# The order at the even layer's turns, stacked odd-layer values, and the softmax scaling on VectorE

## Chip, cores and metric

The kernel runs on all eight cores of one Trainium2 chip. Each core computes 64 of the 512 tokens' outputs by itself; there is no exchange between cores. The metric is the device time of the slowest core in microseconds (us). Before the change the median of three runs is 464.52 us (464.02 to 464.58).

## What is computed

Two residual layers with a SwiGLU network behind each, then a final norm, all in float32, on 512 tokens of width 1024:

```
even layer: z = rmsnorm(h) @ w_in
            mixer A: latent attention, 8 heads, softmax over all 512 keys
            mixer B: dilated attention, 8 heads, with rotary embedding
            h += concat(o_a, o_b) @ w_out ;  h += swiglu(rmsnorm(h))
odd layer:  q, k, v = rmsnorm(h) @ w_qkv
            mixer C: neighbourhood attention, 16 heads,
                     s = q k^T / 8 + bias ; p = softmax(s) ; o = p v
            h += o @ w_out ;  h += swiglu(rmsnorm(h))
out = rmsnorm(h)
```

A core holds its 64 own tokens and the 120 columns of neighbours that the odd layer's windows reach: W = 184 tokens. The even layer's network (u0, d0) is computed for all 184, the odd layer's queries, output product (oo) and network (u1, d1) for the 64 own tokens (NQ) alone.

## The kernel before, in words

Weights come in chunks of 512 KB (128 x 1024 float32; smaller in the first phases). A list of slots, `_slots`, is the program: each slot names a phase and the number of a chunk, or None. All engines walk the same list, and a step that belongs to a tile or a pair runs a fixed number of slots behind it (`tile_at(s, lag)`, `pair_at(s, lag)`). So the order of the work on each engine is fixed by hand, and each engine executes strictly in that order; a wait blocks everything behind it on its engine.

Most products are made exact enough by splitting. ScalarE (ACT) copies a raw chunk to a rounded high part (`split`, L892), VectorE (DVE) subtracts to get the low part (`low`, L1171), and TensorE (PE) multiplies high by high, high by low and low by high. `product` (L509 to L511) does it with three matmuls of 512 columns. `pair_product` (L516, L517) does it for the 184 tokens with two matmuls of 368 and 184 columns. Other products are plain float32, which PE does in two passes (two records per matmul).

The even layer's attention has 24 tiles of 128 queries by 512 keys, three to a head pair, in the order A0 A1 B0 A2 B1 A3 B2 B3. Per tile: `scores` (L561 to L569, lag 0), `minima` (DVE, lag 0), `exps` (ACT, lag 1), `denominators` (reciprocal, DVE, lag 1), `normalise` (GpSimd, called POOL in the profile, L1525, lag 1: probabilities times the reciprocal sum), `turn` (PE transposes, L577, lag 3), a copy of the turned tile (`turned`, ACT or DVE, lag 3), and per head pair `outputs` (L596, lag 4) and the copies to `o` (lag 5). Between them stand the projections: phase A (`keys_a` on ACT copies its keys to kA, `queries_a` on DVE), and B (`swapped` on ACT copies rotary halves to sw; POOL multiplies them by the sine table, L1578 and L1581; DVE adds, L1231 and L1247). The output projection eo (L757) fills the last tiles' slots; its last chunk needs the last head pair. POOL walks the slots in order too: the multiplication of sw in slot s stands ahead of the tile's normalisation in slot s + 1.

At the turn to the network the residual is added, xb0 is written and split, and the norm's root is taken by ACT (`root`, with a table load) and inverted by DVE.

In the odd layer the phase c has three chunks per pair of heads: keys (`pair_product`, then `keys_low`, `keys_c`), queries (own tokens only, L796, then `query_rows`, `turn_queries` L604, `queries_c`), and values. The values are computed with head columns on the partitions and tokens in the columns, summed from two halves (`values_low` on ACT, `values_c` on DVE), scaled by the token's norm, turned by PE (L619) and copied. Then `scores_c` (L610), `minima_c`, `exps_c`, `normalise` on POOL, `turn_c` (L626), `turned_c`, `outputs_c` (L639), `heads_c`. The norm's sum (`residual_norm`, L539) stands after the second chunk of c.

All weight transfers are issued by SyncE (SP, `load`, L481) in the order of the chunks. SBUF is cut in regions of chunk-sized places (NEAR 5, EARLY 12, LATE 9, RING1 and RING2 4 each, LAST 3, MIDDLE 4, TOP 2). A chunk's place is planned by `_places`: the place that comes free first. SP waits for the chunk that held the place before. Region LATE opens when d0 has ended and the odd norm's sum is done (L472); the RING places open when the last chunk of c has been used; LAST when the last pair's outputs are done. The odd layer's output product and network (oo, u1, d1: 74 chunks) run in two halves side by side in 0.43 us a pass (L671, L672), two passes a chunk.

## Time and profile before

| what | value |
|---|---|
| profiled execution, its own time | 463.85 us |
| its slowest core's span (core 7) | 461.8 us (cores 459.1 to 461.8) |
| PE busy | 434.8 us, 94% |
| DVE busy | 268.8 us, 58% |
| ACT busy | 227.7 us, 49% |
| POOL busy | 60.9 us, 13% |
| granted PE clock | 0.99 to 1.00 on all cores |
| moved by DMA | 106.61 MB, 231 GB/s on the mean |

The span runs from the first to the last instruction of a core; the execution's time is 2.05 us more. PE is busy nearly always, so it is the stretches in which it waits, and the number of its instructions, that a change of this kind can move. The even layer's attention is at about 60 to 165 us of the span, its network at 169 to 324, the odd layer's c at 324 to 383, oo at 383 to 393, u1 and d1 at 395 to 456.

### The profile page before, as it was taken

To read this page: it belongs to the slowest core of one execution; us is meant where nothing else is said; L and a number is where in the kernel's file an instruction comes from. 1 tells how busy PE (TensorE), PEld (TensorE's weight loads), DVE (VectorE), ACT (ScalarE), POOL (GpSimd) and SP (SyncE) were. 2 spreads that over 40 slices of the span, in tenths; PEclk is the share of its full clock that TensorE was granted. 3 is DMA by queue.
4 is the path that set the end of the run, shared out by engine and by line. 5 is a ranking of instruction groups with operands and counts; after the bars stand their busy time and mean duration, and the time that the engine had idled before them with its cause. 6 is when DMAs were issued, how large, how long until landed. Compare 5 with 4: busy or idle time off the path is not lost.

```text
span 461.5 us, 7348 instructions; the slowest of 8 cores (459.1 to 461.8 us)
## 1 busy us (share of the span) xinstructions
PE 434.8 (94%) x2754; PEld 348.5 (76%) x2754; DVE 268.8 (58%) x447; ACT 227.7 (49%) x406; POOL 60.9 (13%) x66
## 2 busy tenths in 40 slices
PE   2899999998989989999999999999899999899995
PEld 1688877766668979999999999999789994333531
DVE  1978556666544274799988885666657662312101
ACT  3744465756363365667667663555555642401201
POOL 2110413352334000140000000001100000000000
PEclk9999999999999999999999999999999999999999
DMA  8983233110153759999998779977699999999992
GB/s 215 314 275 108 69 97 97 46 46 1 45 152 125 227 193 307 318 354 318 322 366 262 240 224 287 320 222 225 173 309 333 342 320 267 330 341 342 304 335 69
DMA packets 33602, 106.61 MB, mean 231 GB/s; under 512 B 3936, under 2 KB 5728, under 8 KB 33568
## 3 DMA queue, kind: packets, MB, share of 16 engines
q1 hardware_dynamic: 32672, 104.72, 71.6%
q10 hardware_dynamic: 896, 1.44, 1.0%
q8 instruction: 22, 0.36, 0.3%
q14 instruction: 12, 0.10, 0.1%
HBM read 105.88 MB, written 0.26 MB: 230 GB/s over the span
## 4 chain that ended last, share of the span: by engine, by line
PE 83%; ACT 5%; DVE 4%; issue 3%; DMA 2%; POOL 1%; SPq 0%; ACTq 0%; DVEq 0%
PE ps L516 24%; PE ps L671 13%; PE ps L517 10%; PE ps L509 4%; PE ps L510 4%; PE ps L511 4%; PE ps L757 4%; PE ps L577 2%; PE ps L596 2%; PE ps L796 2%; DMA x_all<-in_xT 2%; PE ps L569 2%; ACT w_hi L892 1%; ACT sw L892 1%; PE ps L672 1%
## 5 line engine op out<-in xcount | busy, mean ns | idle before, releaser
L516 PE MATMUL ps<-xb,w_hi 128*128 128x368 f32 x240 | 70.6, 362 | 1.9 <-DVE w_lo L1171 0.9
L516 PE MATMUL ps<-xb,wf_hi 128*128 128x368 f32 x240 | 70.2, 361 | 0.8 <-DVE xb L1275 0.5
L517 PE MATMUL ps<-xb,w_lo 128*128 128x184 f32 x240 | 59.5, 248 | 0.0
L517 PE MATMUL ps<-xb,wf_lo 128*128 128x184 f32 x240 | 59.2, 247 | 0.0
L1171 DVE TENSOR_TENSOR w_lo<-w_raw,w_hi 128x512 fp32r<-128x512 f32 (+2 forms) x36 | 34.5, 962 | 22.6 <-ACT w_hi L892 22.5
L516 PEld LDWEIGHTS ps<-xb,w_hi 128*128 128x128 f32 x240 | 45.2, 188 | 3.0 <-DVE w_lo L1171 1.9
L516 PEld LDWEIGHTS ps<-xb,wf_hi 128*128 128x128 f32 x240 | 45.1, 188 | 1.4 <-DVE xb L1275 0.7
L517 PEld LDWEIGHTS ps<-xb,w_lo 128*128 128x128 f32 x240 | 45.9, 191 | 0.0
L517 PEld LDWEIGHTS ps<-xb,wf_lo 128*128 128x128 f32 x240 | 45.9, 191 | 0.0
L892 ACT ACTIVATE w_hi<-w_raw 128x512 fp32r<-128x512 f32 (+2 forms) x36 | 26.5, 743 | 12.6 <-PE ps L517 6.0
L1171 DVE TENSOR_TENSOR w_lo<-w_early,w_hi 128x1024 fp32r<-128x1024 f32 x21 | 26.4, 1260 | 7.6 <-ACT w_hi L892 7.6
L1525 POOL TENSOR_TENSOR p<-p,small 128x512 f32<-128x512 f32 x24 | 25.7, 1079 | 33.7 <-DVE small L1196 33.7
L1171 DVE TENSOR_TENSOR wf_lo<-w_early,wf_hi 128x1024 fp32r<-128x1024 f32 x22 | 27.4, 1255 | 4.5 <-ACT wf_hi L892 4.5
L509 PE MATMUL ps<-xn_hi,w_hi 128*128 128x512 f32 x40 | 19.7, 492 | 10.1 <-DVE xn_lo L1370 9.9
L516 PE MATMUL ps<-h,w_hi 128*128 128x368 f32 x96 | 27.6, 359 | 0.3 <-DVE w_lo L1171 0.3
L892 ACT ACTIVATE wf_hi<-w_early 128x1024 fp32r<-128x1024 f32 x22 | 22.9, 1051 | 2.7 <-PE ps L517 2.4
L517 PE MATMUL ps<-h,w_lo 128*128 128x184 f32 x96 | 23.8, 248 | 0.0
L892 ACT ACTIVATE w_hi<-w_early 128x1024 fp32r<-128x1024 f32 x21 | 22.0, 1053 | 2.7 <-PE ps L517 2.2
L516 PE MATMUL ps<-h,wf_hi 128*128 128x368 f32 x80 | 22.9, 358 | 0.2 <-DVE wf_lo L1171 0.2
L757 PEld LDWEIGHTS ps<-o,w_raw 128*128 128x128 f32 x128 | 20.1, 190 | 3.9 <-issue 3.9
L757 PE MATMUL ps<-o,w_raw 128*128 128x184 f32 x128 | 21.4, 320 | 1.3 <-issue 0.7
L509 PEld LDWEIGHTS ps<-xn_hi,w_hi 128*128 128x128 f32 x40 | 8.3, 208 | 16.6 <-issue 12.3
(275 smaller groups left out, 993.9 us busy)
## 6 DMA issues: line engine op xcount, KB each, us to landing
w_early<-in_w_u SPq DMA_DIRECT2D x36, 512.0 KB, 15.0
w_early<-in_w_d SPq DMA_DIRECT2D x24, 512.0 KB, 12.2
w_raw<-in_w_u SPq DMA_DIRECT2D x19, 512.0 KB, 10.9
w_early<-in_w_c SPq DMA_DIRECT2D x12, 512.0 KB, 7.1
w_raw<-in_w_d SPq DMA_DIRECT2D x11, 512.0 KB, 9.8
w_late<-in_w_u SPq DMA_DIRECT2D x10, 512.0 KB, 17.2
w_raw<-in_w_B SPq DMA_DIRECT2D x16, 256.0 KB, 2.9
w_raw<-in_w_eo SPq DMA_DIRECT2D x8, 512.0 KB, 4.8
```

Of the source, the lines that this page charges most:

```text
L509: mm(dst, lhs[0], rhs[0], start=first, stop=False, **kw)
L510: mm(dst, lhs[0], rhs[1], start=False, stop=False, **kw)
L511: return mm(dst, lhs[1], rhs[0], start=False, stop=final, **kw)
L516: mm(halves(dst[:, 0:2 * n], n), lhs[0], pair, start=first, stop=False, skip_group_check=True)
L517: return mm(dst[:, 0:n], lhs[1], pair[:, 0, :], start=False, stop=final, skip_group_check=True)
L569: last = mm(dst, qB[:, buf, Q_LO[r]:Q_LO[r] + P], kB[:, buf, :], start=True, stop=True)
L577: last = nc.tensor.transpose(ps[:, PTB + t % 2, k * P:(k + 1) * P], p[:, t % 4, k * P:(k + 1) * P], ident)
L671: mm(ps[0:NQ, bank, 0:n], lhs, w[:, 0:n], start=first, stop=final)
L757: last = mm(ps[:, m // 2, (m % 2) * W:(m % 2 + 1) * W], raw_tile(c, j), o[:, k, :], start=(k == 0 and m % 2 == 0), stop=(k == 7), skip_gro ...
L892: return nc.scalar.activation(out, in_, ACT.Copy, scale=scale)
L1171: return tt(out, full, high.bitcast(F32), sub)
L1525: tt(pu, pu, rden[:, t:t + 1].to_broadcast([P, n]), mul).then_inc(norm_done, 1)
```

## The change

It has these parts.

- Even attention: `denominators` on DVE now also multiplies the tile's probabilities by the reciprocal (24 times `tensor_scalar_mul`, 128 x 512); POOL keeps this only for the odd layer. `keys_a` on ACT runs before `turned`, the copies to `o` and `split`, where it ran behind them.
- Turn to eo: the first eo chunk's products of the third and fourth tile come last in it, and only they wait for the last `swapped`. Turn to the network: the last two products of the seventh eo chunk are done after the last `outputs`, ahead of the eighth chunk's. A `Sqrt` on a constant runs on ACT behind the residual; one `split` moves a slot ahead.
- Odd values: new phase cv with eight chunks ahead of c. Chunk k reads the k-th 128 input rows of all value columns, out of the eight value chunks, which have all to be there (`values_raw`, places EARLY 0 to 7). Tokens 0 to 119 are the stationary side of `product` against 512 weight columns; for tokens 120 to 183 the high and the low parts lie side by side as 128 stationary columns ("stacked"), with two matmuls, and the two halves of the result are added later. The values thus come out with tokens on the partitions, without transposes. `norm_column` turns the norm to a column, for the scaling. Two instructions instead of one write each low part of xb.
- Odd pairs: phase c has two chunks per pair, queries first, then keys; the pair's steps run at nearly the same lags in slots. Probabilities are kept in the bias tile instead of own buffers. In oo the None slot comes after six chunks instead of seven.
- Loads: the first five chunks of c are issued before the eight of cv. RING now opens behind the last of 16 c chunks. The last c chunk lies in LATE 0.

The diff, cut to its core:

```diff
-    s += [("c", i) for i in range(24)] + [("oo", i) for i in range(7)] + [None, ("oo", 7)]
+    s += [("cv", k) for k in range(KT)] + [("c", i) for i in range(16)]
+    s += [("oo", i) for i in range(6)] + [None, ("oo", 6), ("oo", 7)]
...
+LOADS = list(range(len(CHUNKS)))
+_cv, _kq = CHUNK["cv", 0], CHUNK["c", 0]
+LOADS[_cv:_kq + 5] = [*range(_kq, _kq + 5), *range(_cv, _kq)]
...
+EO_ORDER = [list(range(8 * i, 8 * i + 8)) for i in range(8)]
+EO_ORDER[0] = [0, 1, 4, 5, 6, 7, 2, 3]
+EO_ORDER[7] = EO_ORDER[6][6:] + EO_ORDER[7]
+EO_ORDER[6] = EO_ORDER[6][:6]
...
-        q, r = divmod(s - lag - C0, 3)
+        q, r = divmod(s - lag - C0, 2)
...
+def values_raw(k):
+    return w_early[:, 0:8 * 8 * P].rearrange("p (q k n) -> p q k n", q=8, n=P)[:, :, k, :]
...
+def norm_column():
+    pe.wait_ge(rms_done, ROOT_AT["od"])
+    mm(ps[0:V1, OB, 2 * P:2 * P + 1], rms_b[:, 0:V1], ident[:, 0:1], start=True, stop=True)
+    for a in (0, HD):
+        last = mm(ps[a:a + HD, OB, 2 * P + 1:2 * P + 2], rms_b[:, V1:W], ident[:, 0:1], start=True, stop=True)
+    last.then_inc(ss_done, 1)
...
                 elif phase == "eo":
                     if i == 0:
-                        pe.wait_ge(swap_done, 8)
-                    for j in range(8):
-                        k, m = EO_TILES[8 * i + j]
+                        pe.wait_ge(swap_done, 7)
+                    for n in EO_ORDER[i]:
+                        k, m = EO_TILES[n]
+                        if i == 0 and m == 2:
+                            pe.wait_ge(swap_done, 8)
...
+                elif phase == "cv":
+                    pe.wait_ge(xb_low, KT + i + 1)
+                    hi, lo = parts(c)
+                    for g in range(2):
+                        w = slice(g * S, (g + 1) * S)
+                        product(ps[0:V1, V_BANK + g, :], (xb[:, i, 0, 0:V1], xb[:, i, 1, NQ:W]), (hi[:, w], lo[:, w]), i == 0, i == KT - 1)
+                        both = xb[:, i, :, :].rearrange("p z n -> p (z n)")[:, V1:W + NQ]
+                        mm(ps[:, V_BANK + 2 + g, :], both, hi[:, w], start=(i == 0), stop=False)
+                        last = mm(ps[:, V_BANK + 2 + g, :], both, lo[:, w], start=False, stop=(i == KT - 1))
...
-                if SLOTS[s] == ("c", 1):
+                if SLOTS[s] == ("cv", 1):
                     residual_norm()
...
                 if t is not None:
                     exps(t)
+                if past(s)[0] == "A":
+                    keys_a(past(s)[1])
...
+                if past(s) == ("eo", 7):
+                    nc.scalar.activation(row_scale, gain[:, EPS_COL:EPS_COL + 1], ACT.Sqrt)
...
             def denominators(t):
                 dve.wait_ge(exp_done, t + 1)
                 nc.vector.reciprocal(rden[:, t:t + 1], den[:, t:t + 1]).then_inc(rden_done, 1)
+                if t < NT:
+                    dve.wait_ge(rden_done, t + 1)
+                    nc.vector.tensor_scalar_mul(p[:, t % 4, :], p[:, t % 4, :], rden[:, t:t + 1]).then_inc(norm_done, 1)
...
+                if past(s) == ("cv", 7):
+                    dve.wait_ge(chunk_used, after_chunk("cv", 7))
+                    dve.wait_ge(odcol_done, 1)
+                    nc.vector.tensor_scalar_mul(vC[0:V1, 1, :], ps[0:V1, V_BANK + 1, :], rcol_c[0:V1, 0:1]).then_inc(vC_dve, 1)
+                    for m in (2, 3):
+                        dve.wait_ge(vC_act, m)
+                        stt(out=vC[0:HD, m, :], in0=ps[0:HD, V_BANK + m, :], scalar=rcol_c[0:HD, 1:2], in1=vC[HD:P, m, :],
+                            op0=mul, op1=add).then_inc(vC_dve, 1)
...
-                t = tile_at(s, 1)
-                if t is not None:
-                    normalise(t, p[:, t % 4, :], S)
```

## Rows read from the trace of the kernel before

**Rows 1.** The page: the chain that ended last, by engine.
```profile
PE 83%; ACT 5%; DVE 4%; issue 3%; DMA 2%; POOL 1%; SPq 0%; ACTq 0%; DVEq 0%
```

**Rows 2.** Groups by line: count, busy us, mean ns of one, idle before.
```profile
L1525 POOL TENSOR_TENSOR p<-p,small 128x512 f32<-128x512 f32 x24 | 25.7, 1080 | 33.7 <-DVE small L1196 33.7
...
L1514 DVE TENSOR_SCALAR rows<-rows,small 128x256 f32<-128x256 f32 x1 | 0.4, 352 | 0.0
...
L1226 DVE TENSOR_TENSOR kB<-ps,tBk 128x512 f32<-128x512 f32 x4 | 2.7, 681 | 0.0
...
L1231 DVE TENSOR_TENSOR kB<-kB,sw 128x512 f32<-128x512 f32 x4 | 5.9, 1476 | 0.0
```

**Rows 3.** Timeline, 105 to 116 us: start, us, engine, [idle before].
```profile
105.83 0.16 DVE L1196 RECIPROCAL small<-small 128x1 f32<-128x1 f32 x1 [0.25 <-ACT p L918]
...
109.24 1.18 ACT L892 ACTIVATE kA<-ps 64x512 f32<-64x512 f32 x2
...
110.52 1.49 PE L747 MATMUL ps<-xq,w_raw 128*128 128x184 f32 x8 [1.47 <-issue]
...
112.91 1.28 POOL L1578 TENSOR_TENSOR sw<-sw,tBk 128x512 f32<-128x512 f32 x1 [10.06 <-ACT sw L892]
...
114.14 2.48 POOL L1525 TENSOR_TENSOR p<-p,small 128x512 f32<-128x512 f32 x2
...
115.24 0.66 PE L577 MATMUL ps<-cst,p 128*128 128x128 f32 x4 [0.69 <-POOL p L1525]
```

**Rows 4.** Timeline, 88 to 93 us.
```profile
88.85 1.49 PE L747 MATMUL ps<-xq,w_raw 128*128 128x184 f32 x8 [0.25 <-issue]
...
92.03 0.60 ACT L892 ACTIVATE pt<-ps 128x512 f32<-128x512 f32 x1
```

**Rows 5.** Timeline, 133 to 141 us.
```profile
133.99 0.66 PE L577 MATMUL ps<-cst,p 128*128 128x128 f32 x4 [0.50 <-POOL p L1525]
...
136.13 1.30 ACT L892 ACTIVATE sw<-ps 32x184 f32<-32x184 f32 x4 [2.87 <-DVE qB L1240]
...
137.53 2.73 PE L757 MATMUL ps<-o,w_raw 128*128 128x184 f32 x16 [0.73 <-issue]
...
140.55 0.96 PE L596 MATMUL ps<-pt,vA 128*64 128x184 f32 x9 [0.29 <-issue]
```

**Rows 6.** Timeline, 165 to 185 us.
```profile
165.89 2.73 PE L757 MATMUL ps<-o,w_raw 128*128 128x184 f32 x16 [0.61 <-DVE o L1385]
...
180.65 1.30 DVE L1180 RECIPROCAL rms_b<-rms_b 128x184 f32<-128x184 f32 x1 [0.51 <-ACT rms_b L908]
...
184.29 0.44 PE L516 MATMUL ps<-xb,w_hi 128*128 128x368 f32 x1 [0.88 <-DVE w_lo L1171]
```

**Rows 7.** PE at 50 us, a window of u0, PE at 326 us.
```profile
50.48 0.40 PE L510 MATMUL ps<-w_lo,cn_kv_hi 128*128 128x512 f32 x1
...
54.93 0.40 PE L511 MATMUL ps<-w_hi,xn_lo 128*128 128x512 f32 x1
...
220.00:240.00 20.00, 20.00 (x145) 20.00 (x144) 18.24 (x25) 13.60 (x19) 0.00 (x0) 1.00 1.00 331
...
326.21 0.43 PE L516 MATMUL ps<-xb,wf_hi 128*128 128x368 f32 x1 [0.46 <-DVE xb L1275]
```

**Rows 8.** PE's waits: us in total, times, longest.
```profile
PE ps L610 <- issue: 2.1, 2, 1.3
```

**Rows 9.** First LATE load; windows (last two: DMA share, GB/s); last product.
```profile
328.99 5.04 SPq L481 DMA_DIRECT2D w_late<-in_w_oo  x8
...
329.00:334.00 5.00, 4.58 (x34) 4.36 (x32) 4.03 (x6) 3.66 (x6) 0.00 (x0) 1.00 0.48 147
334.00:381.00 47.00, 45.33 (x403) 41.28 (x404) 30.18 (x80) 24.72 (x62) 3.02 (x7) 1.00 0.99 331
...
387.00:453.00 66.00, 64.26 (x350) 24.96 (x348) 10.63 (x21) 10.23 (x16) 0.00 (x0) 1.00 0.98 325
...
455.77 0.59 PE L672 MATMUL ps<-w_raw,hP 128*64 128x512 f32 x1
```

More of the change, by code:

```diff
@@ L137, in _places @@
     for c in range(U0, len(CHUNKS)):
-        first = min(range(len(free)), key=lambda k: free[k])
+        if CHUNKS[c][0] == "cv":
+            first = [(region, n) for _, region, n in free].index((EARLY, CHUNKS[c][1]))
+        else:
+            first = min(range(len(free)), key=lambda k: free[k])
         _, region, n = free[first]
@@ L177, with _used_slot @@
     LANDINGS.append(_n[raw_place(_c)[0]])
+def _used_slot(c):
+    return SLOT_OF[CV_LAST if CHUNKS[c][0] == "cv" else c]
 def _split_slot(c):
@@ L183, in _split_slot @@
         return max(SLOT_OF[c] - 2, 0)
-    before, n = raw_before(c), WIDE_NO[c]
-    after = 0 if before is None else SLOT_OF[before] + 2
+    before, n = raw_before(CV_LAST if CHUNKS[c][0] == "cv" else c), WIDE_NO[c]
+    after = 0 if before is None else _used_slot(before) + 2
     after = max(after, SLOT_OF[WIDE[n - RING]] + 2 if n >= RING else AT["u0", 0] - 4 + n)
@@ L487, in _ @@
                 sp.dma_start(x_all[:, a:b, :], xT[:, a:b, :]).then_inc(x_landed[n], 16)
-            for c in range(3, len(CHUNKS)):
+            for c in LOADS[3:]:
                 load(c)
@@ L635, in outputs_c @@
                     pe.wait_ge(oP_dve, q)
-                for k in range(2):
+                else:
+                    pe.wait_ge(vC_act, 3)
+                    pe.wait_ge(vC_dve, 3)
+                g, r = divmod(q, 4)
+                for plane, rows, a in ((g, slice(0, V1), 0), (2 + g, slice(0, HD), P)):
                     for hd in range(2):
-                        c = slice(k * P + hd * HD, k * P + (hd + 1) * HD)
-                        last = mm(ps[hd * HD:(hd + 1) * HD, OB, hd * HD:(hd + 1) * HD], vC[0:KC, q % 2, c], ptC[0:KC, q % 2, c],
-                                  start=(k == 0), stop=(k == 1))
+                        h = slice(hd * HD, (hd + 1) * HD)
+                        last = mm(ps[h, OB, h], vC[rows, plane, r * P + hd * HD:r * P + (hd + 1) * HD],
+                                  ptC[rows, q % 2, a + hd * HD:a + (hd + 1) * HD], start=(a == 0), stop=(a == P))
                 last.then_inc(pv_done, 1)
@@ L796, in use @@
                             last = mm(ps[h0:h0 + NQ, Q_BANK, 0:P], xo[:, k, :], raw_tile(c, k), start=(k < 2), stop=(k >= KT - 2))
-                    if part == 2 and q >= 2:
-                        pe.wait_ge(v_sum, q - 1)
-                    for k in range(0 if part == 1 else KT):
-                        if i == 0:
-                            pe.wait_ge(xb_low, KT + k + 1)
-                        last = pair_product(ps[:, bank, :], tile(c, k), xb[:, k, :, :], k == 0, k == KT - 1)
+                    else:
+                        if q == 0:
+                            pe.wait_ge(vC_act, 1)
+                        if q == 1:
+                            pe.wait_ge(vC_dve, 1)
+                        if q >= 2:
+                            pe.wait_ge(k_sum, q - 1)
+                        for k in range(KT):
+                            last = pair_product(ps[:, K_BANK[q % 2], :], tile(c, k), xb[:, k, :, :], k == 0, k == KT - 1)
                 elif phase == "oo":
@@ L894, in split @@
             def split(c):
-                act.wait_ge(landed[raw_place(c)[0]], LANDINGS[c])
+                for e in range(c, CV_LAST + 1) if CHUNKS[c] == ("cv", 0) else (c,):
+                    act.wait_ge(landed[raw_place(e)[0]], LANDINGS[e])
                 if parts_free(c):
@@ L1274, in residual_low @@
                     dve.wait_ge(xb_act, KT * n + m + 1)
-                    stt(out=dst[:, 1, :], in0=x[:, m, :], scalar=gain[:, g:g + 1], in1=dst[:, 0, :].bitcast(F32), op0=mul, op1=sub
-                        ).then_inc(xb_low, 1)
+                    for a, b, to in ((0, V1, NQ), (V1, W, 0)) if n else ((0, W, 0),):
+                        last = stt(out=dst[:, 1, to:to + b - a], in0=x[:, m, a:b], scalar=gain[:, g:g + 1],
+                                   in1=dst[:, 0, a:b].bitcast(F32), op0=mul, op1=sub)
+                    last.then_inc(xb_low, 1)
             def gate(q):
```

200 lines of the change are left out of this document (94 added, 106 removed).

## The prediction, made blind

> **What bounds the kernel now.** I read the page first. Its chain [rows 1] is 83% TensorE (PE), so only two things can save time: fewer or cheaper PE instructions, and stretches in which PE stands still. I then took the timeline of each turn that the diff touches and looked for PE rows with an idle time in brackets, and for who released them. The reader should see in [rows 3, 5] that GpSimd (POOL), at 13% busy, still stops PE: not by its load but by its order. Last I took the windows of the weight traffic [rows 9]. From the opening of region LATE at 329.0 to 453 us the DMA share is 0.98 to 0.99 wherever something may be loaded, and the last product starts at 455.8. So behind the turn to the odd layer a second limit runs beside PE with little slack: the stream of weights. It decides how much of a PE saving counts.
>
> **The change part by part.** Times are of the profiled execution's core 7: span 461.8, own time 463.85, 0.7 below the median of 464.52. I take differences from the span and subtract them from the median.
>
> *Keys before the other copies; scaling on VectorE (DVE).* At 105 to 116 us [rows 3] the reciprocal of a tile is ready at 105.99. POOL however stands in front of the multiplication of sw, a slot ahead, waits 10.06 us for it, runs it for 1.28, and multiplies the tile's probabilities only from 114.14 (two of them in 2.48). PE waits 0.69 for that at 115.24. Before that it waits 1.47 at 110.52 for kA, which ACT copied at 109.24 behind a copy of a turned tile and a split, though its source was ready at 106.2. After the change kA is done by 107.4 and the tile is scaled by about 106.6: both waits go, 1.47 + 0.69 = 2.2 us. ACT's four copies to sw and the next exponential then stand behind each other without a PE wait between; nothing else is due before 117.
>
> The same move costs at the A chunk before [rows 4]. There PE's wait of 0.25 at 88.85 goes, but ACT now idles about 0.45 for the A chunk with a copy and a split behind it that used to fill that time, and the copy of the turned tile at 92.03, on which the output products wait, slides by it and by a part of DVE's multiplication. I count 0.4 lost here.
>
> At the end of the block [rows 5] PE waits 0.50 (for POOL's multiplication), 0.73 (for the last sw copies) and 0.29 (for a turned tile's copy). The first goes with POOL. The second is covered by the six eo tiles now put ahead of the wait (2.73/8 = 0.34 each, 2.0 together). But the third takes over: the output products at 140.55 hang on a chain sw copies 136.13 to 137.43, exponential, reciprocal, [new: multiplication], row minimum, exponential, copy. It starts 0.65 earlier, if the addition L1231 falls from 1.33 (in that place) to 0.68 with POOL quiet (1476 ns on the mean against 681 for L1226, [rows 2]), and gets the multiplication of 0.55 added. Net 0.1, of the 1.52 that the rows seem to offer.
>
> The multiplication itself: the trace before has no such instruction. The nearest is L1514, 256 columns in 352 ns [rows 2]; with the additional columns at its own rate, 0.55 us for 512. The bounds are 0.35 (no more than L1514) and 0.68 (L1226, a two-tensor op of that size). Twenty-four of them are 13.2 us more on DVE against a 25.7 us less on POOL and some 0.65 to 0.8 less in each contended addition. DVE is 58% busy, so the sum is no question; the place in each tile's chain is, see the rivals.
>
> [Rows 2] show 128 x 512 additions with both inputs in SBUF at 1476 ns while POOL multiplied, and 681 ns for one that reads PSUM. The Trainium skill, SBUF — State Buffer, "Who interferes with whom", says the port pair that VectorE and GpSimd share is an exclusive lock, held for the whole instruction; the rows agree. The Trainium skill, VectorE: DVE Perf Modes, "The perf-mode tier table (the rule you actually need)", says that float32 `tensor_scalar` from SBUF to SBUF runs at twice the rate; the same chapter's "Mode 2×_2P — use both read ports for one tensor" says it takes both ports for that. By these the new multiplication would take some 0.42 (an estimate from the rule and L1514's row), and could wait for one of the eight sw multiplications left on POOL (1.28, [rows 3]), which speaks against this change: the chain of [rows 5] would gain 0.1 more and could lose up to 0.3 in other places. No run here shows it yet.
>
> *Turn to the network* [rows 6]. PE waits 0.61 at 165.89 for the last heads. Two eo tiles moved there are 0.68 of work: 0.6 gained. The order of the `split` moved a slot ahead changes nothing on ACT, which has nothing between the two: 0. The early `Sqrt` takes the table load out of the norm's root. The root lets DVE wait 0.51 at 180.65 and PE waits 0.88 at 184.29 behind it for a low part queued on DVE. DVE is busy with a low part until 180.15, so 0.45 of it comes through; the load itself lies where ACT waits for PE.
>
> Even layer and turns: 2.2 - 0.4 + 0.1 + 0.6 + 0.45 = 3.0 (bounds 1.5 and 4.5).
>
> *Odd values.* Before, the values are 8 x 8 pairs of matmuls. A window of pairs alone has 145 matmuls in 20 us, 0.276 a pair [rows 7]: 17.7 us. After, they are 8 x 2 x 5 = 80 matmuls of 512 columns, which follow each other in (54.93 - 50.48)/19 = 0.234 [rows 7]: 18.7. That is 1.0 more. The sixteen transposes go: two lie about 0.1 apart each (the four of [rows 3] end in 0.66 together), so 8 x 0.2 = 1.6 less. Eight changes from a small float32 product back to pairs go too, some 0.05 to 0.15 each: 0.8 less. `norm_column` adds three one-column matmuls, 0.6. The wait of 0.46 for xb at 326.21 [rows 7] goes, since cv asks for one row block at a time, and the two waits of 2.1 in all for the first scores [rows 8] go, as the norm is ready long before the first pair. The per-pair chain has 4.7 us instead of 7.2, but it needs (score 0.5, minimum 0.4, exponential 0.6, reciprocal 0.2, POOL 0.5) under 3 of the 6 between `scores_c` and `turn_c`; ACT and DVE have about 3.2 us of work in each 4.7. Low parts written in two instructions add 0.2 per row block on DVE, under the 2.3 us of a cv chunk. Sum for PE: +1.0 - 1.6 - 0.8 + 0.6 - 0.46 - 2.1 = -3.4 (bounds -2.4 and -4.2).
>
> If PE alone counted, the kernel would be 6.4 faster.
>
> *The weight stream.* The cv chunks need all eight value chunks; their places are freed from the fifth to the twelfth d0 chunk, more than 20 us before use, so nothing waits. But LATE opens behind the norm's sum. In place of one chunk of pairs and one of queries (2.2 + 1.0, and the wait) two cv chunks (4.7) stand before it, so the opening comes at 329.0 - 3.0 + 0.6 = 326.6. Behind it 75 transfers of 0.524 MB remain instead of 74, as the last c chunk lies there now: 39.3 MB. The first 5 us moved 0.7 MB, 15.6 MB go at 331 GB/s in 47 us, and the remaining 23.0 at 325 in 71 [rows 9]. The dip that the trace has at 381 to 387, between two windows shown, closes: eight EARLY places come free early and RING opens when some 29 of 33 allowed transfers are done. The stream ends at 326.6 + 5 + 118 = 449.5, and the last chunk's landing and its two passes put PE's end at 450.7, against 455.77 + 0.59 = 456.4 before: 5.7 gained. That is a little less than PE's 6.4, so the stream decides: 464.5 - 5.7 = 458.8.
>
> **The rivals.**
> - *The stream is quicker.* If it keeps the 331 GB/s throughout, it ends 1.3 earlier, and if the odd layer saves PE 4.2 and the even one 3.3, PE ends 7.5 earlier: 457.0. For it: the same transfers ran at 331 until 381. Against it: 66 us at 325 afterwards, with every core loading.
> - *The even saving is lost on the way.* ACT and DVE wait for each other once per tile; a wait taken away at 110 can come back later in the block, as it does in [rows 5]. Then the even part gives 0 and the stream, opened 3 us later, 2.7: 461.8. For it: that very place. Against it: PE passes 117 to 132 without a wait before.
> - *Slower: the multiplication sits in every tile's chain.* DVE now multiplies tile t ahead of the minimum of tile t + 1, on which ACT's next exponential waits. Exponential 0.9, reciprocal 0.2, multiplication 0.55, minimum 0.7 and hops make about 2.6 us per tile, as much as the shortest slots of PE. Were it exposed in 16 tiles, 8.8 us would be lost, and the result would be 3.1 slower: 467.6. It decides from 5.7/24 = 0.24 us per tile. For it: the queues are strictly ordered and ACT has 2.4 us of sw copies in some of these slots. Against it: a slot lasts 3 to 4 us mostly, and DVE gets back 0.7 in each L1231.
> - *No difference:* even part nothing and a stream at 315 GB/s or a second new wait of about 3 us at cv or oo: 464.5.
>
> **How the numbers follow.** The forecast, 457.5 to 460.8, has 0.50; the quicker stream 0.15; the lost even saving 0.17; slower 0.13; no difference 0.05. A measurement of this kernel tells some 0.2% (0.9 us) from nothing. Faster is the first three, 0.82; same 0.05; slower 0.13. The range takes in the first three cases and the bounds of the terms: PE and stream at their best (4.5 + 4.2 with 331 GB/s, nearly 9) give 455.6; at the other end 463.0.
>
> **What would show it.** In the trace after: no wait of PE at the product behind the fourth A chunk; the outputs of the sixth head pair, in the first eo slots, still waiting over 1 us; the low part L1231 near 0.7; the multiplication's own row; cv as 80 matmuls in 18.7 us; no wait before L610; LATE's first load near 326.6; a window from there to 448 without a dip; and PE waiting for landed weights in the last d1 chunks. The prediction is wrong if PE waits in many tiles for exponentials or copies, if the c chunks wait for scores or turned tiles, or if PE ends over 3 us behind the last landing.

## The result, and the profile after

| | before | after |
|---|---|---|
| median of six executions each | 464.55 us (463.26 to 465.57) | 458.71 us (457.58 to 459.67) |
| ratio | | 0.9876, interval [0.9856, 0.9896] |
| profiled execution, its own time | 463.85 us | 458.90 us |
| slowest core's span | 461.8 us (core 7) | 457.1 us (core 5) |

The kernel is 5.8 us faster (4.8 to 6.7 by the interval); 5.7 were forecast. (In some executions of the experiments a die ran at a lower granted clock; the times below leave those out, and n is the number that is left.)

The rows below are of core 5. The page, its engines and its chain, answers to [rows 1]:

```profile
PE 432.5 (95%) x2696; PEld 344.3 (75%) x2696; DVE 272.3 (60%) x468; ACT 226.4 (50%) x410; POOL 34.1 (7%) x42
...
PE 81%; DVE 5%; ACT 4%; issue 4%; DMA 2%; SPq 1%; ACTq 0%; DVEq 0%
```

PE is busy 2.3 us less and POOL 26.8; the scaling, 25.7 us on POOL ([rows 2]), has become 12.1 us on DVE, and DVE as a whole is busy only 3.5 us more, among other things since its additions got shorter. The groups by line show that row, and the addition beside which POOL multiplied before ([rows 2]: 1476 ns):

```profile
L1251 DVE TENSOR_SCALAR p<-p,small 128x512 f32<-128x512 f32 x24 | 12.1, 503 | 0.8
...
L1286 DVE TENSOR_TENSOR kB<-kB,sw 128x512 f32<-128x512 f32 x4 | 2.7, 680 | 0.0
```

The timeline of the stretch of [rows 3]. The copy to kA starts 0.04 behind its source, and neither the B chunk's product behind it (L788) nor the turned tile (L613) has an idle time in brackets any more:

```profile
106.49 0.49 DVE L1251 TENSOR_SCALAR p<-p,small 128x512 f32<-128x512 f32 x1
...
106.70 1.20 ACT L946 ACTIVATE kA<-ps 64x512 f32<-64x512 f32 x2 [0.44 <-PE ps L547]
...
109.34 1.41 PE L788 MATMUL ps<-xq,w_raw 128*128 128x184 f32 x8
...
110.59 0.60 PE L613 MATMUL ps<-cst,p 128*128 128x128 f32 x4
```

The timeline at the end of the tiles ([rows 5]). The multiplication stands between the reciprocal and the minimum, the next exponential waits for the minimum, and the output products (L632) wait 1.79:

```profile
135.49 0.16 DVE L1248 RECIPROCAL small<-small 128x1 f32<-128x1 f32 x1 [1.25 <-ACT p L973]
135.68 0.49 DVE L1251 TENSOR_SCALAR p<-p,small 128x512 f32<-128x512 f32 x1
136.09 0.68 DVE L1243 CUSTOM_DVE_ANT_0 p<-ps,tM 128x512 f32<-128x512 f32 x1
...
136.81 0.72 ACT L973 ACTIVATE p<-p,small 128x512 f32<-128x512 f32 x1 [1.02 <-DVE small L1243]
...
137.53 0.58 ACT L946 ACTIVATE pt<-ps 128x512 f32<-128x512 f32 x1
...
138.21 1.47 PE L632 MATMUL ps<-pt,vA 128*64 128x184 f32 x16 [1.79 <-issue]
```

A new thing in u0, timeline at 190 to 197 us: POOL multiplies the mask for the odd layer (L1639), two of DVE's low parts take 2.00 instead of 1.22, and PE waits twice (POOL's products come from narrower windows, so that each stands by itself):

```profile
191.44 1.28 POOL L1639 TENSOR_TENSOR bt<-cm,bt 128x368 f32<-128x368 f32 x1
191.80 2.00 DVE L1223 TENSOR_TENSOR wf_lo<-w_early,wf_hi 128x1024 fp32r<-128x1024 f32 x1
192.67 1.96 POOL L1639 TENSOR_TENSOR bt<-cm,bt 128x368 f32<-128x368 f32 x1
...
193.85 0.44 PE L552 MATMUL ps<-xb,wf_hi 128*128 128x368 f32 x1 [0.68 <-DVE wf_lo L1223]
...
194.59 1.28 POOL L1639 TENSOR_TENSOR bt<-cm,bt 128x368 f32<-128x368 f32 x1
194.95 2.00 DVE L1223 TENSOR_TENSOR wf_lo<-w_early,wf_hi 128x1024 fp32r<-128x1024 f32 x1
...
197.00 0.43 PE L552 MATMUL ps<-xb,wf_hi 128*128 128x368 f32 x1 [0.67 <-DVE wf_lo L1223]
```

The odd pairs, timeline of one of them. To be read from the bottom: the scores (L650) wait for the minimum of the pair before, L1389 at 366.32. It stands behind queries (L1382) and keys (L1370, L1372), which stand behind a low part (L1223). That waited for ACT's split, and the split stands behind the last exponential. The same rows come again 4.99 us later:

```profile
361.72 0.45 ACT L1034 ACTIVATE bt<-bt,small 128x184 f32<-128x184 f32 x1 [2.53 <-DVE small L1389]
...
362.84 1.06 ACT L946 ACTIVATE w_hi<-w_raw 128x1024 fp32r<-128x1024 f32 x1
...
363.93 1.23 DVE L1223 TENSOR_TENSOR w_lo<-w_raw,w_hi 128x1024 fp32r<-128x1024 f32 x1 [1.22 <-ACT w_hi L946]
365.18 0.46 DVE L1382 TENSOR_TENSOR o<-ps,rms_q 64x64 f32<-64x64 f32 x2
365.67 0.35 DVE L1370 TENSOR_TENSOR kC<-ps,cm 128x184 f32<-128x184 f32 x1
366.06 0.35 DVE L1372 TENSOR_TENSOR kC<-kC,rms_b 128x184 f32<-128x184 f32 x1
366.32 0.34 DVE L1389 CUSTOM_DVE_ANT_0 bt<-ps,bt 128x184 f32<-128x184 f32 x1
...
366.82 0.55 PE L650 MATMUL ps<-kC,o 128*128 128x184 f32 x2 [0.26 <-DVE small L1389]
```

The first load into LATE (the SP queue's timeline), then the windows that answer to [rows 9] (last two columns: DMA share, GB/s).

```profile
327.01 0.33 SPq L517 DMA_DIRECT2D w_late<-in_w_c  x1
```

```profile
327.00:332.00 5.00, 5.00 (x27) 4.04 (x26) 4.85 (x6) 3.80 (x5) 0.00 (x0) 1.00 0.79 262
332.00:375.00 43.00, 42.32 (x356) 37.04 (x357) 24.74 (x64) 20.79 (x60) 2.46 (x5) 1.00 1.00 331
375.00:382.00 7.00, 7.00 (x50) 3.96 (x50) 2.78 (x13) 2.26 (x12) 1.48 (x3) 1.00 0.96 273
382.00:449.00 67.00, 65.26 (x352) 25.54 (x352) 10.63 (x21) 10.67 (x20) 0.00 (x0) 1.00 0.98 329
```

The window of 7 us between the long ones still moves less, 273 GB/s at a share of 0.96. Of the kernel before, the same stretch is:

```profile
381.00:387.00 6.00, 6.00 (x39) 3.23 (x40) 1.89 (x8) 2.00 (x7) 0.92 (x2) 1.00 0.61 195
```

So the dip has closed for the most part.

The cores' starts differ by up to 2.5 us, as their inputs land at different times. So the kernels are compared by milestones, counted on each core from its first A product (L773), as the median of the eight cores in the one profiled execution of each kernel. "Bound" is the number of cores whose last product ends within 1.2 us of the last landing of a weight chunk, where the smallest distance found is 1.12. The last column is another measure, from all executions: the span of a die's slowest core, median over the dies that are left in, with their number. Before has 461.9 (8), 462.3 (13) and 462.1 (16) beside e1 to e4, e5 to e8 and e9 to e11.

| kernel | eo | u0 | d0 | odd layer | LATE | oo | u1 | last landing | last product | bound | die's slowest core |
|---|---|---|---|---|---|---|---|---|---|---|---|
| before | 80.24 | 112.21 | 215.98 | 266.45 | 271.54 | 325.70 | 337.45 | 395.95 | 398.90 | 0 | 461.9 to 462.3 |
| after | 76.47 | 109.25 | 213.23 | 263.71 | 269.24 | 319.06 | 332.38 | 392.45 | 394.19 | 3 | 456.65 (12) |
| e1 | 78.82 | 111.06 | 214.50 | 264.97 | 270.50 | 320.53 | 333.85 | 394.20 | 395.57 | 4 | 459.35 (8) |
| e2 | 78.66 | 111.10 | 215.41 | 265.88 | 270.96 | 325.12 | 336.93 | 396.13 | 398.39 | 0 | 461.4 (7) |
| e3 | 76.48 | 109.25 | 213.15 | 263.61 | 268.69 | 322.84 | 334.59 | 393.16 | 396.27 | 2 | 458.65 (8) |
| e4 | 80.24 | 112.21 | 216.49 | 266.96 | 272.50 | 322.52 | 335.85 | 397.34 | 398.47 | 7 | 461.5 (5) |
| e5 | 76.47 | 109.25 | 212.63 | 263.11 | 268.64 | 317.22 | 330.55 | 393.30 | 394.42 | 8 | 457.7 (7) |
| e6 | 76.48 | 109.25 | 213.14 | 263.62 | 269.15 | 318.96 | 332.29 | 384.91 | 393.74 | 0 | 456.2 (8) |
| e7 | 76.47 | 109.25 | 213.22 | 263.70 | 269.23 | 317.82 | 331.14 | 384.42 | 392.60 | 0 | 455.2 (8) |
| e8 | 76.48 | 109.25 | 213.17 | 263.64 | 268.33 | 319.31 | 332.63 | 392.76 | 394.14 | 3 | 456.8 (6) |
| e9 | 76.48 | 109.26 | 212.09 | 262.58 | 268.11 | 317.92 | 331.25 | 392.84 | 393.96 | 8 | 457.1 (9) |
| e10 | 76.79 | 108.72 | 212.78 | 263.26 | 268.80 | 318.62 | 331.94 | 392.76 | 393.89 | 7 | 456.5 (8) |
| e11 | 76.79 | 108.72 | 211.59 | 262.06 | 267.60 | 316.18 | 329.50 | 392.27 | 393.39 | 8 | 455.8 (11) |

Up to u0 a milestone repeats within 0.01 from kernel to kernel. Behind it cores of one execution differ by up to 1.8, medians of kernels with the same even layer by up to 0.6, and the last landing by about 1 with the rate of the stream.

### The profile page after: what moved, and what is told of

Read it like the earlier page. It is cut to its first block, busy times and chain, and to the rows that moved or that the text cites. A ratio compares the mean times of both kernels' runs of the same rounds, so it can differ in the third digit from the quotient of the medians.

```text
span 457.1 us, 7206 instructions; the slowest of 8 cores (455.1 to 457.1 us)
## 1 busy us (share of the span) xinstructions
PE 432.5 (95%) x2696; PEld 344.3 (75%) x2696; DVE 272.3 (60%) x468; ACT 226.4 (50%) x410; POOL 34.1 (7%) x42
## 4 chain that ended last, share of the span: by engine, by line
PE 81%; DVE 5%; ACT 4%; issue 4%; DMA 2%; SPq 1%; ACTq 0%; DVEq 0%
PE ps L552 20%; PE ps L712 13%; PE ps L553 9%; PE ps L545 5%; PE ps L546 5%; PE ps L547 5%; PE ps L800 4%; PE ps L632 2%; PE ps L613 2%; PE ps L605 2%; DMA x_all<-in_xT 2%; PE ps L788 2%; ACT w_hi L946 1%; PE ps L601 1%; PE ps L713 1%
## 5 line engine op out<-in xcount | busy, mean ns | idle before, releaser
L552 PE MATMUL ps<-xb,wf_hi 128*128 128x368 f32 x208 | 60.7, 360 | 1.6 <-DVE wf_lo L1223 1.3
L552 PE MATMUL ps<-xb,w_hi 128*128 128x368 f32 x208 | 60.9, 361 | 0.7 <-DVE w_lo L1223 0.3
L553 PE MATMUL ps<-xb,w_lo 128*128 128x184 f32 x208 | 51.5, 247 | 0.0
L553 PE MATMUL ps<-xb,wf_lo 128*128 128x184 f32 x208 | 51.4, 247 | 0.0
L1223 DVE TENSOR_TENSOR w_lo<-w_raw,w_hi 128x512 fp32r<-128x512 f32 (+2 forms) x34 | 30.3, 897 | 19.1 <-ACT w_hi L946 18.9
L552 PEld LDWEIGHTS ps<-xb,wf_hi 128*128 128x128 f32 x208 | 39.1, 188 | 2.5 <-DVE wf_lo L1223 1.8
L552 PEld LDWEIGHTS ps<-xb,w_hi 128*128 128x128 f32 x208 | 39.1, 188 | 1.7 <-DVE w_lo L1223 1.0
L553 PEld LDWEIGHTS ps<-xb,wf_lo 128*128 128x128 f32 x208 | 39.8, 191 | 0.0
L553 PEld LDWEIGHTS ps<-xb,w_lo 128*128 128x128 f32 x208 | 39.8, 191 | 0.0
L1223 DVE TENSOR_TENSOR w_lo<-w_early,w_hi 128x1024 fp32r<-128x1024 f32 x24 | 29.2, 1222 | 9.8 <-ACT w_hi L946 9.8
L1223 DVE TENSOR_TENSOR wf_lo<-w_early,wf_hi 128x1024 fp32r<-128x1024 f32 x22 | 28.2, 1289 | 2.3 <-ACT wf_hi L946 2.3
L946 ACT ACTIVATE w_hi<-w_early 128x1024 fp32r<-128x1024 f32 x24 | 25.1, 1053 | 3.9 <-PE ps L553 2.2
L1551 DVE SCALAR_TENSOR_TENSOR own_hid<-ps,small,own_silu 64x512 f32<-64x512 f32 (+1 forms) x6 | 4.2, 708 | 28.1 <-ACT own_silu L1199 28.1
```

The costliest lines, as they stand in the source:

```text
L552: mm(halves(dst[:, 0:2 * n], n), lhs[0], pair, start=first, stop=False, skip_group_check=True)
L553: return mm(dst[:, 0:n], lhs[1], pair[:, 0, :], start=False, stop=final, skip_group_check=True)
L946: return nc.scalar.activation(out, in_, ACT.Copy, scale=scale)
L1223: return tt(out, full, high.bitcast(F32), sub)
```

## The experiments

The first four take the change apart.

**e1: scaling back on GpSimd.**

```diff
 def denominators(t):
     nc.vector.reciprocal(rden[:, t:t + 1], den[:, t:t + 1]).then_inc(rden_done, 1)
-    if t < NT:
-        dve.wait_ge(rden_done, t + 1)
-        nc.vector.tensor_scalar_mul(p[:, t % 4, :], p[:, t % 4, :], rden[:, t:t + 1]).then_inc(norm_done, 1)
 # GpSimd
+t = tile_at(s, 1)
+if t is not None:
+    normalise(t, p[:, t % 4, :], S)
```

> The kernel after, with the even tiles' scaling by the inverse sum back on GpSimd (in its old place in the slot) and everything else as after. Own theory: the copy to kA and the scaling hide behind the same wait, so without the scaling on VectorE the early kA only makes PE reach the turned tile sooner: PE again waits for POOL near 113 us, for 1.5 + 0.7 = 2.2 us, and 0.5 at the last turn of the block; time 458.7 + 2.5 = 461.2 (460.5 to 461.8). Rival, the parts add up: only POOL's own waits of before, 0.69 + 0.50, return: 459.9. Rival, the multiplication in VectorE's chain costs as much as it saves: 458.7 or less.

Measured 462.07 us (n = 3, 460.99 to 462.41). eo comes 2.35 later than in after, of which 1.81 is left at u0 and 1.38 at the last product. The timeline of its core 6:

```profile
110.42 1.28 POOL L1627 TENSOR_TENSOR sw<-sw,tBk 128x512 f32<-128x512 f32 x1 [8.95 <-ACT sw L946]
111.66 2.49 POOL L1574 TENSOR_TENSOR p<-p,small 128x512 f32<-128x512 f32 x2
...
112.76 0.66 PE L613 MATMUL ps<-cst,p 128*128 128x128 f32 x4 [1.32 <-POOL p L1574]
```

PE waits 1.32 here (2.2 were expected), where it waited 0.69 with the late kA: the early copy lets it arrive sooner at the same obstacle. At eo the 2.35 are the own theory's size. At the end the two measures differ: 1.38 on the median core of one execution, 2.7 on the slowest cores of all (459.35 against 456.65), four cores being bound here. The second is the own theory's 2.5; the first, of one execution, can't be told from the rival's 1.2. The median time lies 0.3 above the stated range. So the wait in the timeline and the milestone at eo carry the argument here, and not the end.

**e2: the kernel before with only the scaling on VectorE.** The same edit as e1, the other way round.

> The kernel before, with only the scaling moved to VectorE. Own theory: the wait of 1.47 for kA stays, POOL's 0.69 and 0.50 go, and 0.1 to 0.3 is lost at other copies: 464.5 - 1.0 = 463.5 (462.9 to 464.1). Rival, the scaling alone is the even part's gain: 464.5 - 3 = 461.5. Rival, the chain on VectorE is exposed: slower than 464.5, up to 467.

Measured 463.04 and 464.08 us (n = 2), as expected. u0 comes 1.11 earlier than before, the last product and the slowest cores 0.5. PE's wait for kA is there unchanged, from its timeline:

```profile
109.91 1.18 ACT L892 ACTIVATE kA<-ps 64x512 f32<-64x512 f32 x2
...
111.20 1.49 PE L747 MATMUL ps<-xq,w_raw 128*128 128x184 f32 x8 [1.47 <-issue]
```

Up to u0, then, the scaling alone brings 1.11, all else of the even part 1.15 (e1), and both together 2.96: 0.7 more than the sum of the two, as each hides part of the other's wait.

**e3: all even-layer edits on the kernel before.** That is the diff of `denominators`, `keys_a`, `EO_ORDER`, `Sqrt` and `split`, as shown ahead of the prediction.

> The kernel before with all edits of the even layer and its turns (scaling on VectorE, keys ahead of the other copies, order of eo, early Sqrt, one split moved), odd layer and loads as before. Own theory: u0 starts 3.2 earlier and d0 3.3 earlier as in after, LATE opens 3.3 earlier, and nothing gives that back: 464.5 - 3.3 = 461.2 (460.8 to 461.8). Rival, the stream of weights in the old order limits the end, and a part of it is given back: 462.5 or more, with PE waiting for landings in d1.

Measured 461.43 us (n = 3, 460.69 to 462.22). The last product ends 2.63 earlier than before, the slowest cores 3.25: the gain at u0, 2.96, comes through.

**e4: the odd part and its loads alone.** The kernel after with those edits undone.

> The kernel after with the even layer and its turns as before: the odd values, pairs, slots and loads alone. Own theory: from the start of the odd layer to u1 PE needs 2.3 less, as in after; LATE opens 0.5 later than before and the stream then runs 0.8 shorter without the dip, so the last landing is only 0.3 to 0.8 earlier than before, and eats the slack of 1.8 us that was there: end 2.0 to 2.4 earlier: 464.5 - 2.2 = 462.3 (461.9 to 463.0). Rival, the stream does not matter: 464.5 - 2.6 = 461.9. Rival, the odd part brings nothing, all is the even part's: 464.5.

Measured 463.57 us (n = 1), and before 465.47 (n = 1) on the same chip. u1 starts 1.60 earlier than before, but the last product ends only 0.43 earlier, and seven of eight cores are bound. PE's waits for landings (line, releaser, us in total, times, longest) from u1 on, on core 4:

```profile
PE ps L705 <- DMA w_raw<-in_w_d: 0.5, 2, 0.3
PE ps L705 <- DMA w_top<-in_w_d: 0.2, 1, 0.2
PE ps L705 <- DMA w_late<-in_w_d: 0.2, 1, 0.2
```

The expectation had the mechanism, but its stream was too quick: LATE opens 0.96 later than before and the last landing is 1.39 later, where an earlier one was expected. So "the odd part takes the slack of the stream and then stops" holds, and its worth alone is some 0.4, by both measures. On the slowest cores the even part alone gives 3.25, the odd part alone 0.4, both together about 5.4: the rest, some 1.7 by either measure, fits what the odd part can only earn once the even part has opened the stream earlier. With n = 1 for e4 its size is rough.

The next four look at the pairs and at the stream.

**e5: the minimum ahead of queries and keys, on VectorE in the pairs.**

```diff
+q = pair_at(s, 4)
+if q is not None:
+    minima_c(q)
 q = pair_at(s, 2)
 if q is not None:
     queries_c(q)
     keys_c(q)
-q = pair_at(s, 4)
-if q is not None:
-    minima_c(q)
```

> The kernel after, with one change on VectorE in the odd pairs: the minimum of pair q stands ahead of the queries and keys of pair q + 1, not behind them. Own theory: in the trace of after the chain minimum, exponential, copies, split (ACT), low part, queries, keys, minimum (DVE) closes on itself once per pair, in 4.99 us, and PE waits 0.2 to 0.5 for the minimum ahead of the scores in at least four pairs; the edit takes queries and keys (1.1 us) out of that chain, and the start of the odd layer to its output product becomes 1.3 to 1.5 shorter (55.3 to 54.0). The end moves by 0.3 to 0.5 only, since the stream of weights, opened at the same time, holds the last chunks on most cores: 458.3. Rival, the stream does not bind: end 1.4 earlier, 457.3. Rival, PE's waits come from the keys themselves: nothing changes.

Measured 459.62 us (n = 3, 458.91 to 459.93). The minimum now comes first, and the scores don't wait (timeline of core 5):

```profile
362.44 0.35 DVE L1389 CUSTOM_DVE_ANT_0 bt<-ps,bt 128x184 f32<-128x184 f32 x1
...
363.58 0.35 DVE L1372 TENSOR_TENSOR kC<-kC,rms_b 128x184 f32<-128x184 f32 x1
...
364.27 0.53 PE L650 MATMUL ps<-kC,o 128*128 128x184 f32 x2
```

From the start of the odd layer to oo it takes 54.11 us on the median core instead of 55.35 in after: 1.24 less, and the theory of the closed chain stands. Yet the time is not less than after's, and 1.3 above the 458.3 expected. PE's waits from 388 us on, core 5:

```profile
PE ps L712 <- DMA w_raw<-in_w_d: 0.9, 2, 0.8
...
PE ps L712 <- DMA w_top<-in_w_d: 0.3, 1, 0.3
PE ps L712 <- DMA w_late<-in_w_d: 0.2, 1, 0.2
```

**e6: after with a shorter stream.** The first eight d1 transfers bring 256 of 1024 columns; the products use old weights for the rest.

```diff
+if phase == "d1" and i < 8:
+    sp.dma_start(raw(c)[:, 0:2 * P], streams[phase][i][:, 0:2 * P]).then_inc(landed[place], 16)
+    return
```

> The kernel after, with the transfers of the first eight d1 chunks cut to a quarter (256 of 1024 columns; the rest of each chunk holds old weights), 3.1 MB or 9.6 us less of the stream at its end, and no product left out. Own theory: after runs at both limits at once; u1 to the end of d1 takes 61.99 on the median of the cores, 61.45 before, where the last landing was 2.96 ahead of the end; so the end comes 0.5 earlier on the cores where it lies 1.1 behind the last landing and not at all on those where it lies 2.5 behind: 458.4. Rival, the stream decides by itself, as the prediction has it: it ends 9 earlier, and PE by its own count 0.7 to 1.5 earlier: 457.2 to 458.0. Rival, only PE counts: 458.7.

Measured 458.67 us (n = 4, 457.64 to 459.08): the time of after. From u1 to the last product every core takes 61.45, as in the kernel before; in after three cores took 61.98 to 62.12. So in that execution the stream held three cores by 0.5 to 0.7, none of them the slowest one (core 5 ended 2.58 behind its last landing), and PE's own count ends 5.16 earlier than before.

**e7: e5 and e6 together.**

> Both edits, the minimum ahead of queries and keys, and the cut transfers. Own theory: with the stream out of the way the whole 1.4 us of the pairs reaches the end: 458.4 - 1.4 = 457.0. Rival, the stream never held e5 back: the same time as e5. This pair against e5 and e6 tells whether the weight stream is the second limit behind PE.

Measured 457.15 us (n = 4, 456.59 to 457.44). With uncut transfers the edit of the pairs brought nothing (457.7 against 456.65 on the slowest cores, so rather a loss), with cut ones it brings 1.0 there (455.2 against 456.2), 1.1 at the last product and 1.5 in the median time. That shows that the stream is the second limit, and that after stands right at the point where it takes over.

**e8: the norm's sum half a chunk earlier,** to open LATE earlier.

```diff
 elif phase == "cv":
     for g in range(2):
+        if i == 1 and g == 1:
+            residual_norm()
```

> The kernel after, with the odd norm's sum between the two halves of the second cv chunk instead of behind it. Its source on POOL is ready at 325.16 in after, PE takes it at 326.15. Own theory: LATE opens 0.9 earlier, the last landing is 0.9 earlier, and the end 0.5 earlier on the cores that the stream holds, so 458.3; PE's own work is the same, but for at most 0.2 of waiting for POOL. Rival, the opening of LATE does not set the stream's end: last landing unchanged. Rival, only PE counts: 458.7 to 458.9.

Measured 459.42 us (n = 3, 457.90 to 460.03). LATE opens 0.91 earlier, and the last landing is 0.31 later. That fits the rival, but from opening to landing the medians of after, e5, e8 and e4 are 123.3, 124.2, 124.4 and 124.8, each from one execution, and cores of one execution differ by 2 us or more. An effect of 0.9 can't be told in that.

The last four look for the next version.

**e9: the mask's products held back.**

```diff
 pool.wait_ge(cmask_landed, 16)
+pool.wait_ge(chunk_used, after_chunk("u0", i))
 b = bt[:, (i - 22) // 2:(i - 22) // 2 + 2, :]
```

> The kernel after, with POOL's four products of the mask (L1639) each held until the u0 chunk in whose slot they stand (22, 26, 30, 34) is used, so that they run from 220 us on, one by one, instead of at 190.5 to 195.9. Own theory: in after they run while DVE still makes up for the turn to the network; two low parts take 2.00 instead of 1.22 us and PE waits 0.84 twice, at 193 and 196, which the kernel before did not, since there they came at 195 to 202. Spread, each costs DVE some 0.8 in a stretch with a prefetch of four chunks, and PE waits for none: d0 starts 1.5 to 1.7 earlier against the first A chunk, LATE opens and the last chunk lands as much earlier, and the end with it: 458.7 - 1.5 = 457.2 (456.7 to 457.8). Rival, the stream does not follow the opening of LATE (the run with the early norm moved its opening by 0.8 and not its end): PE earlier by 1.5 at u1, end unchanged within 0.3, 458.6. Rival, the contention costs as much where it goes: 458.7.

Measured 458.94 and 459.12 us (n = 2), where 457.2 was expected. On its timeline POOL's products stand alone, the first at

```profile
223.24 1.68 POOL L1640 TENSOR_TENSOR bt<-cm,bt 128x368 f32<-128x368 f32 x1 [87.06 <-PE ps L553]
```

and both waits of 0.7 in u0 are gone. d0 starts 1.14 earlier, which is less than the 1.5 expected, as the loss differed by core: u0 to d0 took 103.1 to 105.0 in after and takes 102.5 to 103.2 here. u1 starts 1.13 earlier, the last product ends 0.23 earlier, and all eight cores are bound: the first rival, that the stream doesn't follow its opening, came.

**e10: the minimum of tile t ahead of the reciprocal and scaling of tile t - 1,** in the even layer.

```diff
+t = tile_at(s, 0)
+if t is not None:
+    minima(t)
 t = tile_at(s, 1)
 if t is not None:
     denominators(t)
 ...
-t = tile_at(s, 0)
-if t is not None:
-    minima(t)
```

> The kernel after, with VectorE's row minimum of tile t ahead of the reciprocal and the multiplication of tile t - 1, in the even attention. Own theory: the multiplication's price is in the chain exponential, reciprocal, multiplication, minimum, exponential, which ends in the copy that PE waits for at 136.09 + 1.96 us in after; the minimum could run from 134.2 on, and the next exponential then starts as ACT gets free. The wait of 1.79 falls to 0.5 to 0.9, the one at 92 us (0.88) perhaps as well: u0 starts 1.0 to 1.5 earlier against the first A chunk, and everything behind follows: 457.4. Rival, ACT alone sets the chain: nothing. Rival, the later multiplications make PE wait for turned tiles elsewhere: slower by up to 1.

Measured 458.15 and 458.66 us (n = 2), where 457.4 was expected. The timeline of core 5 shows the wait that was 1.79:

```profile
136.50 1.47 PE L632 MATMUL ps<-pt,vA 128*64 128x184 f32 x16 [0.95 <-ACT pt L946]
```

That is 0.84 less (0.95), but eo itself starts 0.32 later, and u0 is 0.53 earlier, half of what was expected. The wait of 0.7 at the outputs near 93 us, where before waited 0.25 a little earlier ([rows 4]), stays.

**e11: e5, e9 and e10 together.**

> The kernel after with three edits together: mask products spread, the minimum first in the even tiles, and the minimum first in the odd pairs. Own theory: the first two move the whole kernel behind them, stream included, by 2.5 to 3.0; the third frees PE by 1.24 in the pairs, but the stream takes that back, as it did before: 458.7 - 2.8 = 455.9 (455.2 to 456.8). Rival, the stream does not follow its opening: 458.0 or more, with d1 waiting for landings by 3 us or more. It is also the candidate for a version faster than both.

Measured 458.29 us (n = 3, 458.14 to 459.43), ratio to before 0.9871 [0.9842, 0.9901], where after has 0.9876. u1 starts 2.88 earlier than in after, the last product 0.80 earlier. The own theory's 455.9 missed, and the rival's picture came: all eight cores are bound, and u1 to the last product takes 63.8 instead of 61.45. The slowest cores point to a gain of 0.85 over after (455.8 against 456.65), which the medians and their intervals don't resolve.

**e12: e11 and e8 together.**

> The three edits of the combined run, and with them the odd norm's sum between the halves of the second cv chunk: the earliest opening of LATE that these edits give. In eight runs with uncut transfers and the 75 of the new loads the last landing lay 123.2 to 124.9 us behind the opening (medians of the cores). Own theory: LATE opens 0.8 earlier than in the combined run, 266.8 us behind the first A chunk, the last landing is at 391.2 (390.6 to 391.8) and the end 1.1 behind it on all cores; time 458.3 - 0.8 = 457.5 (456.9 to 458.4). Rival, the stream's end is fixed by something else, such as what the cores draw together from memory: landing at 392.3 to 392.8 again, as in the four runs that opened LATE between 267.6 and 268.8, and 458.3.

No execution is left to be compared (n = 0). Whether an opening still earlier moves the stream's end stays open.

## Why the prediction was right, and where its steps missed

The number and the order of its parts held, the number in part by luck. 5.8 against 5.7 is closer than the steps earn: in the two profiled executions the last product of the slowest core ends only 4.75 earlier (456.36 to 451.61, where 450.7 was forecast), the median core's 4.71 earlier by the table, and the slowest cores of the dies 5.25 to 5.65. Four steps did as put: at 105 to 116 us both waits are gone; the addition fell from 1476 to 680 ns; the outputs of the sixth pair still wait over 1 us (1.79); the last landing is at 449.24 us on the median core and at 449.03 on the slowest, where 449.5 was forecast. Of its signs, "no wait before L610" did not come: the scores wait in several pairs, a small form of what it names as a sign of being wrong.

*Scaling on VectorE.* Predicted 0.55 us, measured 503 ns on the mean, 486 on the median and up to 620. The working as written doesn't give 0.55: L1514's 352 ns and 256 more columns at its own rate would be 0.70. The estimate from the rule of double rate in the Trainium skill, VectorE: DVE Perf Modes, "The perf-mode tier table (the rule you actually need)", was put at 0.42. Worked out again it is 0.485, and the trace agrees: a low part takes 1.22 us for 1024 columns and 0.69 for 512, 1.04 ns a column, and half of that for 256 columns on top of 352 ns gives 485. The rival of an exposed multiplication did not come: its price is the part of the wait of 1.79 that e10 takes away, 0.84 (0.53 net at u0), once, not in 16 tiles. Nor was the multiplication held by a sw multiplication on POOL for more than 0.13, the distance from 620 to 486.

*Even layer and turns: forecast 3.0, measured 2.96 at u0 and 2.75 at d0.* The sum is right and its terms are not. Up to u0 the steps had 2.2 - 0.4 + 0.1 + 0.6 = 2.5; it was 0.5 better. With the products of both kernels lined up one by one (core 7 of before, core 5 of after), 0.45 is lost up to the outputs near 93 (forecast 0.4), 2.57 gained from there to the turned tile at 115 (forecast 2.2), and 1.67 from there to eo (forecast 0.50 + 0.73). e1 and e2 show where the pieces hang together: the wait for kA and the one for POOL lie behind each other, and removing one alone gives 1.1. The last step, 0.45 at the norm's root, is there: the reciprocal no longer waits (0.51 before), and PE's waits in u0 up to 190 us are at most 0.3, where one was 0.88. But it was lost again to a step that the prediction had not made. The mask's load is issued by ACT in the slots of u0 and lands 10.4 to 11.6 us later, differing by core. It is issued 3.5 us earlier than before, where u0 starts 2.96 earlier, and POOL's products of it start 3.8 earlier on the median core: 24.0 to 25.1 behind the start of u0, where it was 25.1 to 25.7. There they meet low parts for which PE has no slack yet. From u0 to d0 the median core takes 103.77 before, 103.98 after and 102.84 in e9, so the kernel before paid a part of this too. The prediction named the contention and put it at the sw multiplications only. The Trainium skill, SBUF — State Buffer, "Who interferes with whom", says that an operation of VectorE with two SBUF inputs contends with a GpSimd instruction that reads SBUF; the 2.00 us against 1.22 for L1223, and e9, in which PE's two waits go as soon as POOL moves, agree. So does the lock held for a whole instruction, which the prediction cites: L1223 ends at 193.80, 1.08 behind the POOL product that ran when it started (192.72), and the next one at 196.95, 1.08 behind 195.87.

*Odd layer: forecast 3.4, measured 2.3.* From its start to u1, core 7 of before takes 71.00 us and core 5 of after 68.68. Summing the distances between PE's starts by line gives these terms:

| term | forecast | measured |
|---|---|---|
| values and keys, without waits | +1.0 | -0.2 |
| transposes of the values | -1.6 | -1.6 |
| column of the norm | +0.6 | +0.4 |
| waits (xb, scores) | -2.6 | -3.0 + 1.5 = -1.5 |
| outputs | 0 | +1.1 |
| changes between kinds and all else | -0.8 | -0.5 |

Two errors went opposite ways. A pair costs 0.29 in a c chunk (seven in 2.02 us), not the 0.276 of the window in u0, so the new values cost nothing extra (cv without the two norms takes 18.93, forecast 18.7). And the wait for the scores doesn't go away. In five pairs the scores start 0.1 to 0.4 later behind the turned queries than the 0.11 us of the pairs without a wait, 1.5 in all; the profile lists 0.5 of it, in two waits of 0.26. The failed step is the sentence that ACT and DVE have 3.2 us of work in 4.7. They do (DVE 3.0, ACT 2.3 in each round), but work that fits is not the condition. The two wait for each other in a fixed order, and the round from minimum to minimum takes 4.99, 0.3 more than the forecast period. e5 shows it by taking 1.1 us of DVE's work out of that round, and PE gets back 1.24. The outputs cost 1.1 more, with the same 64 matmuls, now over 120 and 64 rows instead of 92 and 92; that term had been left out.

*The stream.* The forecast said that PE gains 6.4, the stream allows 5.7, and the stream decides. Measured: PE by itself gains 5.16 (e6), and the stream holds three cores back by 0.5 to 0.7. So both limits end together, and "the stream decides" missed on five cores of eight, the slowest among them: PE's gain was sized 1.2 too high. That this second limit is real is shown by e4 (1.60 at u1, 0.43 at the end), by e5 against e7, and by the eight bound cores of e9 and e11. LATE opened at 327.01 on core 5 (326.6 forecast) and on the median core 2.30 earlier than before, against 2.4 forecast. The working of its +0.6 does not add up (4.7 against 2.2 + 1.0 and the wait of 0.46 is 1.0); from the start of the odd layer to the opening it is 5.1 before and 5.5 after. One premise holds only in part, that the end follows the opening. From after to e1 to e4 it does (openings 269.24, 270.50, 272.50; landings 392.45, 394.20, 397.34). But after, e5, e8, e9, e10 and e11 open between 267.60 and 269.24 and land between 392.27 and 393.30 in no order. What holds the landing there is not shown.

## What to carry to other kernels

When the engine that sets the time has a second limit right beside it, here the stream of weights, say what each allows by itself and test them one at a time: an edit that frees PE by 1.24 us was worth nothing with the stream in place and 1.0 to 1.5 us with it cut. A chain across two in-order engines that closes on itself once per period is a bound of its own, even if the engines are 39% and 53% idle; look for the instruction in it that could stand earlier. And what a landing releases does not move by the same amount as the stage beside it: the mask's products moved 3.8 us where the network moved 2.96, and what they newly overlap is part of the price.

## What the runs showed of the hardware

- A low part of DVE (128 x 1024, both inputs in SBUF) that starts while a product of POOL (128 x 368, both inputs in SBUF) runs takes 2.00 us instead of 1.22 and ends 1.08 to 1.10 us behind that product: 193.80 behind 192.72 and 196.95 behind 195.87 in after, 199.11 behind 198.03 and 201.04 behind 199.94 before. The other way round, POOL's product ends 0.83 behind the low part that ran when it started: 194.63 behind 193.80 in after, 224.92 behind 224.09 in e9. So in these rows the two take turns by whole instructions, and the later one pays what is left of the earlier one.
- With eight cores loading at a DMA share of 0.98 to 1.01, a core gets 325 to 338 GB/s in windows of 37 us or more. The Trainium skill, DMA: Bandwidth & Descriptors, "Specifications", gives some 358 GB/s as the limit of memory for one core; the highest of these windows stays 6% below it. In a single execution the 39.3 MB behind the opening of LATE took 122.0 to 124.1 us on different cores.
- In no run did the last product end sooner than 1.12 us behind the last landing, and on 48 of the 50 cores counted as bound the distance was just that (1.16 and 1.20 on the others).
